# Up-projection tiles of a float32r FFN as two 64-row products side by side

### Which function is being tuned?

```python
def swiglu(x, w1, w3, w2):
    return (jax.nn.silu(x @ w1) * (x @ w3)) @ w2

x = x + 0.5 * swiglu(rms_norm(x, ffn1_norm[l]), ffn1_w1[l], ffn1_w3[l], ffn1_w2[l])
...                                   # gated linear attention and dilated attention, projected back into x
x = x + 0.5 * swiglu(rms_norm(x, ffn2_norm[l]), ffn2_w1[l], ffn2_w3[l], ffn2_w2[l])
return rms_norm(x, final_norm)
```

### What does the change do?

All units of the up phases but three (the first two of the first feed-forward and the first of the second, which keep the code of before) go through a new function. It multiplies both tiles of the unit at once: while rows 0 to 63 of the array work on one tile, rows 64 to 127 work on the other, and each matmul has 64 rows, 128 columns and 512 tokens. After all eight chunks the tiles swap halves and the chunks are gone through again with the other 64 rows. A unit is thus 96 matmuls of 64 rows instead of 48 of 128. Between the two passes TensorE waits for a new semaphore that the last matmul of each tile raises, and both tiles end together at the end of the unit.

```diff
--- before.py
+++ after.py
@@ -266,6 +266,7 @@
         gla_rstd = sem("gla_rstd")
         gla_half = sem("gla_half")
         unit_done = sem("unit_done")
+        rows_swapped = sem("rows_swapped")
         gain_landed = sem("gain_landed")
         x_turned = sem("x_turned")
         x_moved = sem("x_moved")
@@ -1168,6 +1169,24 @@
                                    m_hi[:, k, :], m_lo[:, k, :], pos == 0, pos == len(order) - 1)
                 last.then_inc(tile_done, 1)
 
+            def two_tiles(slot, banks, pairs):
+
+                half = P // 2
+                for turn in range(2):
+                    if turn:
+                        pe.wait_ge(rows_swapped, 2 * pairs)
+                    for k in range(KC):
+                        for w_part, h_part in ((w_hi, h_hi), (w_hi, h_lo), (w_lo, h_hi)):
+                            opens = turn == 0 and k == 0 and w_part is w_hi and h_part is h_hi
+                            closes = k == KC - 1 and w_part is w_lo
+                            for w in range(2):
+                                rows = slice(half * (w ^ turn), half * (w ^ turn) + half)
+                                col = (w * KC + k) * P
+                                ins = nc.tensor.matmul(ps[banks[w]][:], w_part[slot][rows, col:col + P],
+                                                       h_part[rows, k, :], start=opens, stop=closes and turn == 1)
+                                if closes:
+                                    ins.then_inc(tile_done if turn else rows_swapped, 1)
+
             def channel_sums(n, bank, squares):
 
                 nc.tensor.matmul(ps[bank][:], ones, squares, start=True, stop=True).then_inc(sums_done, 1)
@@ -1188,18 +1207,23 @@
                     if in_tokens(layer, kind, a):
                         continue
 
+                    swaps = (-2 if layer == 0 else FT - 3) + (PARTS[0][1] if a else 0)
+
                     def up(i, j, first=False, fresh=False):
                         pe.wait_ge(w_split, u0 + j + 1 + 2 * i)
-                        for w in range(2):
-                            t = t0 + 4 * i + 2 * j + w
+                        if not first:
                             if not fresh:
-                                pe.wait_ge(tile_out, t + BANK_CREDIT - 3)
-                            tile_of((u0 + j) % 2, w, 2 * j + w, wait=h_ready if first and w == 0 else None,
-                                    base=8 * layer)
-                            if first and w == 0 and layer:
-                                pe.wait_ge(sq_added, 9 * layer)
-                                pe.wait_ge(tile_out, BANK_CREDIT + t0)
-                                channel_sums(NORM[layer], 6, sumsq[:])
+                                pe.wait_ge(tile_out, t0 + 4 * i + 2 * j + 1 + BANK_CREDIT - 3)
+                            two_tiles((u0 + j) % 2, (2 * j, 2 * j + 1), swaps + 2 * i + j + 1)
+                        else:
+                            for w in range(2):
+                                pe.wait_ge(tile_out, t0 + 4 * i + 2 * j + w + BANK_CREDIT - 3)
+                                tile_of((u0 + j) % 2, w, 2 * j + w, wait=h_ready if w == 0 else None,
+                                        base=8 * layer)
+                                if w == 0 and layer:
+                                    pe.wait_ge(sq_added, 9 * layer)
+                                    pe.wait_ge(tile_out, BANK_CREDIT + t0)
+                                    channel_sums(NORM[layer], 6, sumsq[:])
 
                     def first_unit():
```

### What did one profiled run look like?

The page is one execution under the profiler, slowest core; times in us unless marked ns, Lnnn a source line. Parts: engine busy times, 40 slices in busy tenths (PEclk is TensorE's granted clock), DMA queues, the critical chain, the costliest instruction groups (busy, mean ns, idle before and its releaser), DMA issues.

```text
span 983.4 us, 11835 instructions
## 1 busy us (share of the span) xinstructions
PE 965.2 (98%) x4554; PEld 786.2 (80%) x4554; DVE 486.5 (49%) x616; ACT 347.5 (35%) x453; POOL 50.6 (5%) x35
## 2 busy tenths in 40 slices
PE   8999999999999999999989899999999999999997
PEld 6888888888888886888867678788888888888885
DVE  6854532244444456634386659644453234444325
ACT  7323221122232336331656764533322123322313
POOL 0850000000000000000021000000000000000000
PEclk9999999999999999999999999999999999999999
DMA  8232222323211233222121103223212232223212
GB/s 316 86 129 85 75 97 96 117 86 112 102 69 65 96 112 122 86 94 86 43 76 54 44 1 129 86 91 123 85 64 97 96 129 86 85 91 143 86 43 85
DMA packets 16305, 92.63 MB, mean 94 GB/s; under 512 B 1936, under 2 KB 2320, under 8 KB 8080
## 3 DMA queue, kind: packets, MB, share of 16 engines
q1 hardware_dynamic: 15984, 91.89, 26.4%
q10 hardware_dynamic: 288, 0.28, 0.1%
HBM read 90.07 MB, written 2.10 MB: 94 GB/s over the span
## 4 chain that ended last, share of the span: by engine, by line
PE 92%; DVE 3%; ACT 2%; issue 2%; DMA 1%; POOL 0%; SPq 0%; DVEq 0%; ACTq 0%; POOLq 0%
PE bank L1156 29%; PE bank L1157 28%; PE bank L1158 28%; PE bank L1467 1%; PE bank L1451 1%; PE bank L1437 1%; ACT w_hi L432 1%; DMA x<-in_xT 1%; DVE gt L963 0%; PE bank L1229 0%; PE bank L1359 0%; PE bank L1231 0%; PE bank L1236 0%; PE bank L1181 0%; PE bank L1410 0%
## 5 line engine op out<-in xcount | busy, mean ns | idle before, releaser
L1156 PE MATMUL bank<-h_hi,w_hi 128*128 128x512 f32 x824 | 323.8, 393 | 0.0
L1158 PE MATMUL bank<-h_hi,w_lo 128*128 128x512 f32 x824 | 320.7, 389 | 0.0
L1157 PE MATMUL bank<-h_lo,w_hi 128*128 128x512 f32 x824 | 320.7, 389 | 0.0
L432 ACT ACTIVATE w_hi<-raw 128x2048 fp32r<-128x2048 f32 (+2 forms) x88 | 156.6, 1779 | 338.2 <-PE bank L1158 336.7
L711 DVE TENSOR_TENSOR w_lo<-raw,w_hi 128x2048 fp32r<-128x2048 f32 (+2 forms) x88 | 187.0, 2125 | 85.2 <-ACT w_hi L432 85.0
L1156 PEld LDWEIGHTS bank<-h_hi,w_hi 128*128 128x128 f32 x824 | 154.7, 188 | 34.7 <-issue 2.1
L1157 PEld LDWEIGHTS bank<-h_lo,w_hi 128*128 128x128 f32 x824 | 154.7, 188 | 32.4 <-issue 1.0
L1158 PEld LDWEIGHTS bank<-h_hi,w_lo 128*128 128x128 f32 x824 | 154.7, 188 | 32.3
L757 DVE TENSOR_TENSOR prod<-bank,rstd 128x512 f32<-128x512 f32 x44 | 30.4, 690 | 183.6 <-PE bank L1158 183.6
L1156 PE MATMUL bank<-g_hi,w_hi 128*128 128x512 f32 x272 | 105.8, 389 | 0.0
L1157 PE MATMUL bank<-g_lo,w_hi 128*128 128x512 f32 x272 | 105.8, 389 | 0.0
(11 more groups left out here) (218 smaller groups left out, 858.8 us busy)
## 6 DMA issues: line engine op xcount, KB each, us to landing
raw<-in_up SPq DMA_DIRECT2D x43, 1024.0 KB, 4.8
raw<-in_w_proj SPq DMA_DIRECT2D x8, 1024.0 KB, 4.8
raw<-in_down1a SPq DMA_DIRECT2D x8, 768.0 KB, 4.3
raw<-in_down2a SPq DMA_DIRECT2D x8, 768.0 KB, 4.4
raw<-in_down1b SPq DMA_DIRECT2D x8, 640.0 KB, 3.8
raw<-in_down2b SPq DMA_DIRECT2D x5, 1024.0 KB, 4.8
raw<-in_w_v SPq DMA_DIRECT2D x4, 1024.0 KB, 4.8
raw<-in_w_o SPq DMA_DIRECT2D x4, 1024.0 KB, 4.8
```

Source lines behind the costliest of these rows:

```text
L432: nc.scalar.activation(w_hi[u % 2][:, 0:size], raw[u % 2][:, 0:size], ACT.Copy).then_inc(w_round, 1)
L1156: nc.tensor.matmul(out, a_hi, b_hi, start=first, stop=False)
L1157: nc.tensor.matmul(out, a_hi, b_lo, start=False, stop=False)
L1158: return nc.tensor.matmul(out, a_lo, b_hi, start=False, stop=last)
```

### What were the times without the change?

| | before |
|---|---|
| time, median of 2 runs | 985.05 us (984.99 to 985.1) |
| the profiled execution: time, span | 985.22 us, 983.4 us |
| granted TensorE clock, mean | 0.997 |
| TensorE matmul (PE) busy | 965.2 us, 98% |
| TensorE weight load (PEld) busy | 786.2 us, 80% |
| VectorE busy | 486.5 us, 49% |
| ScalarE busy | 347.5 us, 35% |
| chain that ended last | PE 92%, of which the three matmul lines L1156 to L1158 have 85% |

### What was predicted before the run?

The prediction took TensorE, busy 98% of the span, to bound the up phases. It added 16 us for slower pairs and 14 us for drains at the swaps to 985 us, giving 1015 us, range 980 to 1070 us.

### Faster or slower?

New time over old: 1.022, so slower.

The change makes the kernel slower: 1007.4 us (1006.4 to 1008.4) against 985.05 us, a ratio of 1.022 with a 95% interval of 1.0199 to 1.0242. The clock is granted as before (0.997), so the 22 us are lost at full speed.

A forecast was written before the change was run, and what follows sets the result against it.

The forecast's parts named there:

- That VectorE and ScalarE have slack, so that two tiles ending together cost nothing: Up phases: VectorE and ScalarE have slack inside a unit of 10.9 us, so tiles ending together should cost nothing.
- That pairs of 64-row matmuls overlap: Both array halves: plain f32 pairs in the trace take 0.136 us, against 0.120 for one 128-row matmul, so halves overlap.
- That a pair costs 8 ns more than a matmul of 128 rows, 16 us in all: Changed up units: half of the 16 ns seen in f32 pairs stays, 1968 x 0.008 = +16 us.
- The 16 ns by which the f32 pairs of the attention seemed to exceed one full matmul: Plain f32 matmuls in the trace: a pair at 0.136 us is 16 ns over one full matmul at 0.120.
- That no pair beats the pace of one full matmul: Changed up units: each half has its own change of weights between two matmuls, so no pair below 0.227 us.
- The strongest way to the other side: Up phases: one half changes weights while the other streams, 28 us less, 971 us with drains; no separate chance given.
- those 14 ns: Matmul pace in the up phases: what 0.227 us has over 512 columns at 2.4 GHz, 14 ns a pair.
- That the swap drains the array, 0.33 us each and 14 us in all: Swap inside each changed unit: the next matmul starts only when the last has ended, 41 x 0.33 = +14 us.
- The 0.16 us for running the last matmul out to its end: At each swap: the next matmul waits for the last to end, 0.39 - 0.23 = 0.16 us late.
- The other half, an estimate of 0.16 us for the semaphore and the first load: At each swap: as much again as the 0.16 us run-out, for the semaphore and the first load.
- the time would be 999 us, within 2%, if pairs cost no more than a full matmul: Whole kernel: pairs at no more than 0.227 us give 999 us; the chance of within 2% was 0.37.
- the larger of the two terms in the sum: Changed up units: the +16 us for pairs, beside +14 us for drains.

### Why the prediction came out near, with one term that was not there and two that were missing

**What the change cost, by the runs.** The kernel went from 985.05 to 1007.4 us. The main cause is the wait of TensorE for its own last matmuls in the middle of each unit: with the wait taken away (and the halves not swapped) the kernel took 991.3 us, with the wait kept and the halves not swapped 1007.1 us, and with three waits a unit in place of one 1039.3 us. That is 0.39 us for each of 41 waits, 16 us of the 22. A second cause is 2.9 us at the three places where a down phase follows an up phase: with the first down tile released earlier the kernel took 1004.55 us. Some 3 us are left. They agree with what the trace shows at each change between matmuls of 128 and of 64 rows, distances of 0.32 and 0.33 us where 0.227 is usual, some 0.2 us for each of twelve changes, one at each start and end of a stretch of pairs, about 2.4 us in all. That part was read from the trace alone and not tried by itself; the prediction had no term for it.

**That VectorE and ScalarE have slack, so that two tiles ending together cost nothing: wrong at the ends of phases.** Inside a phase it held: in the trace no changed unit waits for VectorE or ScalarE. But the first down tile was released by the read of the gate tile, and this had always been done long before. When the gate tile ended with the value tile, 1.28 us passed between starts instead of 0.23. The 0.32 us that stay when this wait is taken away are what a change between 64 and 128 rows takes elsewhere in the trace too. The prediction looked at the length of a unit and not at what the next phase waits for.

**That pairs of 64-row matmuls overlap: right.** The prediction took it from pairs in plain f32 in the attention stages. The 1968 pairs in float32r overlap fully: by the start times in the trace the second starts 3 to 4 ns behind the first, and a pair lasts as long as one matmul, 0.39 us. The Trainium skill, "TensorE: Matmul & The Clock Gate", Part 3, The mechanism, has about 4 ns between starts of matmuls in different row groups; this trace agrees, with its 3 to 4 ns.

**That a pair costs 8 ns more than a matmul of 128 rows, 16 us in all: wrong.** It cost nothing: pairs start 226.7 ns apart, as the matmuls of 128 rows did, to a tenth of a nanosecond over long stretches. The 16 ns by which the f32 pairs of the attention seemed to exceed one full matmul, 0.136 against 0.120 us, come from averages over whole short stretches, which take in the late starts at their ends. By the start times in the trace of the kernel before, the eight distances from pair to pair and on to the next matmul are 0.21 us at first and at last and 0.112 us six times between; the eight matmuls of 128 rows that they were compared with start 0.109 us apart, with 0.203 us to what follows. So the difference inside a stretch is 3 ns, and the rest of the 16 ns is paid once at the ends of a stretch; the prediction charged half of it to each of the 1968 pairs. It also read those pairs as alternating two by two: the code of the attention changes halves at every matmul, as the new kernel does, and the two starts of a pair lie 6 to 7 ns apart.

**That no pair beats the pace of one full matmul: right, and so there was no gain to set against the waits.** The strongest way to the other side was that one half changes weights while the other streams, by which the prediction saw up to 14 ns a pair to gain, 28 us over all. None of it came: the pace stays at 226.7 ns, and the two halves go on together, within 4 ns of each other. What those 14 ns are made of is not shown by any run. The Trainium skill, "TensorE: Matmul & The Clock Gate", Part 3, The mechanism, says that weight loads overlap with running matmuls when the row groups differ; the pairs here are no faster for it, at 226.7 ns. In this trace the weight load of a pair does lie beside a running pair (0.19 us from 143.35 us, where a pair starts too), but in the kernel before the load for a matmul of 128 rows lies beside a running matmul in the same way (0.19 us from 139.84 us).

**That the swap drains the array, 0.33 us each and 14 us in all: right in mechanism, a little small.** It measured 0.39 us and 16 us. The 0.16 us for running the last matmul out to its end was right (0.385 - 0.227). The other half, an estimate of 0.16 us for the semaphore and the first load, was too small: behind the end came 0.095 us until the next matmul, 0.11 us by which the second pair is late, and 0.03 us over the next few pairs. The trace of the kernel before had the late second matmul already. Where dense work starts after the scores of the attention, the first matmul starts at 432.05 us, and the second follows 0.34 us later instead of 0.227:

```profile
432.39 0.40 PE L1157 MATMUL bank<-w_lo,h_hi 128*128 128x512 f32 x1
```

**The sum.** 1015 us was forecast and 1007.4 came: 16 us for pairs that were not there, against 2 us more for the drains and 6 us for waits and changes at the ends of phases and stretches that the sum did not have. That it came near is in part luck, as these errors cancel. The prediction said that the time would be 999 us, within 2%, if pairs cost no more than a full matmul. They cost no more, and the time is 2.2% up all the same, by the terms that were missing. The direction and the mechanism of the main cost, the drain, were right; the larger of the two terms in the sum was not.

### What carries over to other kernels?

Splitting the contraction in two halves side by side gave TensorE no pace here, where a matmul already filled all 128 rows: the columns are the same, and a pair takes as long as one full matmul. A wait of TensorE for its own result costs more than the late start itself shows, here 0.39 us in all (1.7 matmuls of 512 columns) against 0.25 us at that start, so price each such wait by the distances between starts, those after it included. When a price per matmul is read from a short stretch, leave out the first and the last distance, as they hold the cost of the change and not the pace. When a change moves the end of a tile, look up everything that counts that tile as done, above all the first work of the next phase.

### What did the runs show of the hardware?

Two float32r matmuls of 64 rows x 128 columns x 512 in the two row halves, writing two banks, run fully side by side: 226.7 ns for the pair, the same as for one of 128 rows, with 3 to 4 ns between their starts. So at this size two products of 64 rows take together no longer than one of 128.

A change between matmuls of 128 rows and of 64 rows costs some 0.2 us, seen here at the start of the first changed unit (timeline of PE of the changed kernel):

```profile
30.37 0.39 PE L1158 MATMUL bank<-h_lo,w_hi 128*128 128x512 f32 x1
30.60 0.39 PE L1159 MATMUL bank<-h_hi,w_lo 128*128 128x512 f32 x1
30.92 0.50 PE L1185 MATMUL bank<-h_hi,w_hi 64*128 64x512 f32 x2
31.25 0.40 PE L1185 MATMUL bank<-h_lo,w_hi 64*128 64x512 f32 x2
31.49 0.40 PE L1185 MATMUL bank<-h_hi,w_lo 64*128 64x512 f32 x2
```

The starts are 0.32, 0.33 and 0.24 us apart where 0.227 is usual. Between two changed units, with the same waits in the program, the starts stay 0.227 us apart. The Trainium skill, "TensorEngine Tiling (Array Packing)", Key Properties, says that a change of the tiling mode drains TensorE while a change of the tile within a mode does not. The trace agrees with the first half in that the change costs time, by these distances; whether the array was empty is not shown, as the next start comes 0.32 us behind a matmul whose record lasts 0.39 us. It agrees with the second by the alternating pairs, 226.7 ns apart, which never wait for each other.
